# A hybrid encoder block in float32: order of the first transfers, place of the sums of squares, and order of the VectorE queue into the second pair of the first projection

### What does this kernel compute?

```python
def swiglu(x, w_in, w_out):
    g, u = jnp.split(x @ w_in, 2, axis=-1)
    return (jax.nn.silu(g) * u) @ w_out

# D_MODEL 1024, SEQ 1024, D_FF 2752, float32
x = x + 0.5 * swiglu(rmsnorm(x, norm_ffn1[l]), ffn1_w_in[l], ffn1_w_out[l])   # the change acts here
h = rmsnorm(x, norm_mix[l])
... # retention branch and windowed attention branch, gated and merged, projected by w_out
x = x + merged @ w_out[l]
x = x + 0.5 * swiglu(rmsnorm(x, norm_ffn2[l]), ffn2_w_in[l], ffn2_w_out[l])
return rmsnorm(x, norm_final)
```

### What was edited?

Five things change, all in the first feed-forward block. (1) All eight blocks of x are put on the DMA queue ahead of the weights `st_b` of pair 0 and of the tail's weights; before, three of them stood behind those. The split of `st_b` moves from behind the fifth block to behind the eighth on ScalarE and VectorE, and two squares move one place ahead. (2) The second half of the matmuls that sum the squares moves from between the two passes of `first_unit` into the second pass, ahead of its third block, and the column sums move from behind its third to behind its fifth block. (3) The spread of the inverse roots moves from the second pass into `tail_unit`, behind its first block. (4) On VectorE the last two splits of pair 2's weights move ahead of the combinations of quarter 0 and the order of pair 2's first steps changes; on the DMA queue the load of pair 3's `st_b` moves ahead of the five stores of quarter 0. (5) On GpSimd `scale_second` moves ahead of a sum of weights late in the block.

```diff
--- before.py
+++ after.py
@@ -680,8 +680,11 @@
                 store_first(0)
                 sp.wait_ge(lo1, 10)
                 load_wa(3)
+                sp.wait_ge(lo1, 12)
+                load_wb(3)
                 store_rest(0)
-                for J in range(2, NP - 3):
+                pair_in(2, 1, False, second=False)
+                for J in range(3, NP - 3):
                     pair_in(J, J // 2, J % 2 == 1)
                 sp.wait_ge(tlo, 4)
                 for m in (0, 4, 5):
@@ -725,12 +728,10 @@
 
             load_x(XO[0])
             load_wa(0)
-            for m in XO[1:5]:
+            for m in XO[1:]:
                 load_x(m)
             load_wb(0)
             sp.dma_start(stage[:, :, :], wtail.rearrange("p (k j) -> p k j", k=KT)).then_inc(wtail_loaded, 16)
-            for m in XO[5:]:
-                load_x(m)
             ffn()
 
             def load_tile(t):
@@ -931,14 +932,13 @@
                         first_rows(0)
                     mm = first_tile(t, 0)
                 mm.then_inc(first_up, 1)
-                first_rows(1)
                 for t in range(KT):
+                    if t == 2:
+                        first_rows(1)
                     mm = first_tile(t, 1)
-                    if t == 2:
+                    if t == 4:
                         pe.wait_ge(rows_copied, 1)
                         column_sums(3, 0, of_rstd).then_inc(first_total, 1)
-                    if t == 6:
-                        spread(1, 3)
                 mm.then_inc(prod1, NPROD)
 
             def tail_unit():
@@ -947,6 +947,8 @@
                 pe.wait_ge(wlo_done, 1)
                 for k in range(KT):
                     mm = k_step((6, 7), k, tw, a_hi, a_lo, P, k == 0, k == KT - 1)
+                    if k == 0:
+                        spread(1, 3)
                 mm.then_inc(unit_done, 1)
 
             def ffn():
@@ -1650,7 +1652,7 @@
             act.dma_start(par[:, :], params).then_inc(par_loaded, 16)
             act.dma_start(col[:, :], cols).then_inc(const_loaded, 16)
             act.dma_start(ident, ident_in).then_inc(const_loaded, 16)
-            SQUARED_AT = {1: (0,), 3: (1,), 5: (2,), 6: (3,), 7: (4, 5, 6, 7)}
+            SQUARED_AT = {1: (0,), 2: (1,), 4: (2,), 6: (3,), 7: (4, 5, 6, 7)}
 
             def square(t):
                 act.activation(sq1[t], two(x[:, XO[t], :]), ACT.Square).then_inc(sq_done, 1)
@@ -1669,7 +1671,7 @@
                 if t == 0:
                     act.wait_ge(wa_loaded, 16)
                     high1(0)
-                if t == 4:
+                if t == 7:
                     act.wait_ge(wb_loaded, 16)
                     act.activation(hi_b[:, 0:3:2, :], st_b[:, 2:5:2, :], ACT.Copy).then_inc(hi1, 3)
                 for done in SQUARED_AT.get(t, ()):
@@ -1995,21 +1997,16 @@
                 dve.tensor_tensor(lo, f32(lo) if copied is None else copied, f32(moving(t_hi, a_hi, r, ks)), ALU.subtract
                                   ).then_inc(klo, 1)
 
-            def pair_in(J, before, set_at, odd, Q, read_first=False):
+            def pair_in(J, before, set_at, odd, Q):
                 nxt = J + 1
                 c21(before, 3 - set_at)
                 low1(J, 2)
                 low1(J, 3)
                 product_left(before, 1 if odd else 0, Q)
                 c11(J, set_at)
-                if read_first:
-                    c22(J, set_at)
-                    weight_sums(nxt)
-                    low1(nxt, 0)
-                else:
-                    weight_sums(nxt)
-                    low1(nxt, 0)
-                    c22(J, set_at)
+                weight_sums(nxt)
+                low1(nxt, 0)
+                c22(J, set_at)
                 low1(nxt, 1)
                 c12(J, set_at)
                 product_right(J, 0 if odd else 1, Q + 1 if odd else Q)
@@ -2028,8 +2025,8 @@
                                   ).then_inc(lo2_done, 1)
                 combo_low(0, 2)
                 c12(J, set_at, to=ps[:, set_at + 2, :])
+                c21(J, set_at)
                 combo_low(0, 3)
-                c21(J, set_at)
 
             def add_read(s, n, bank, m, part):
 
@@ -2160,6 +2157,8 @@
                 weight_sums(second)
                 low1(second, 1)
                 c12(nxt, 3, u2_0)
+                low1(second, 2)
+                low1(second, 3)
                 dve.wait_ge(tail_b, 1)
                 dve.wait_ge(b_stored[3], was_stored(Q0, 3, 0))
                 dve.tensor_tensor(t1_at, b12, b11, ALU.subtract).then_inc(craw, 1)
@@ -2168,7 +2167,15 @@
                 dve.wait_ge(b1_done, 1)
                 third_combo(Q0)
                 product_right(nxt, 0, 1)
-                pair_in(2, 1, 0, False, 1, read_first=True)
+                c21(nxt, 3)
+                product_left(nxt, 0, 1)
+                c11(second, 0)
+                low1(3, 0)
+                c22(second, 0)
+                weight_sums(3)
+                low1(3, 1)
+                c12(second, 0)
+                product_right(second, 1, 1)
                 pair_in(3, 2, 3, True, 1)
                 for J in range(4, NP - 1):
                     pair_in(J, J - 1, 3 * (J % 2), J % 2 == 1, J // 2)
@@ -2192,7 +2199,7 @@
                 a_low(0, m, t)
                 if t == 0:
                     low1(0, 0)
-                elif t == 4:
+                elif t == 7:
                     dve.wait_ge(hi1, 4)
                     dve.tensor_tensor(lo_b[:, 0:3:2, :], st_b[:, 2:5:2, :], f32(hi_b[:, 0:3:2, :]), ALU.subtract).then_inc(lo1, 3)
             for k in range(K4):
@@ -2614,8 +2621,8 @@
                 pair_in(third, NP - 4, False, before)
                 scale_first(third)
                 combos(second, True, before)
+                scale_second(second)
                 weight_sums2(1)
-                scale_second(second)
                 scale_first(second)
                 combos(last, False, Q)
                 weight_sums2(0)
```

### What did one profiled run look like?

One profiled execution on the slowest core, in us unless ns is written; L12 is line 12 of the kernel. 1 busy time (PEld: TensorE's weight loads), 2 busy tenths in 40 slices (PEclk: granted clock), 3 DMA queues, 4 the chain that ended last, 5 costly groups with the idle time before them and its releaser, 6 DMA issues.

```text
span 945.0 us, 10920 instructions; the slowest of 8 cores (937.2 to 945.0 us)
## 1 busy us (share of the span) xinstructions
PE 915.4 (97%) x4153; PEld 747.6 (79%) x4153; DVE 665.5 (70%) x748; ACT 452.5 (48%) x534; POOL 325.7 (34%) x236
## 2 busy tenths in 40 slices
PE   4999999999999999999999999999999999999996
PEld 2688788888888888887778888888988878878885
DVE  3877766666666566666977676748966638689885
ACT  5743333333333333334546556535824435669664
POOL 0123344434434354265787777782000000000000
PEclk9999999999999999999999999999999999999999
DMA  8015324323243234437844526413813255999993
GB/s 256 37 50 157 107 89 123 123 67 123 78 135 101 89 104 134 141 101 227 306 146 177 202 68 212 140 40 129 274 67 134 61 202 186 323 307 310 325 310 113
DMA packets 73379, 148.17 MB, mean 157 GB/s; under 512 B 5232, under 2 KB 37104, under 8 KB 68464
## 3 DMA queue, kind: packets, MB, share of 16 engines
q1 hardware_dynamic: 61008, 135.07, 44.4%
q10 hardware_dynamic: 12320, 12.42, 4.4%
HBM read 126.76 MB, written 20.71 MB: 156 GB/s over the span
## 4 chain that ended last, share of the span: by engine, by line
PE 80%; DVE 4%; DMA 2%; POOL 2%; issue 1%; ACT 1%; ACTq 0%; SPq 0%; DVEq 0%
PE ps L821 53%; PE ps L994 24%; DMA low_plain<-w 1%; POOL lo L2596 1%; PE ps L1020 1%; PE ps L1069 1%; DMA st_b<-win 1%; DVE x L2039 1%; DVE a_lo L1995 0%; DVE t_lo L1995 0%; PE ps L1003 0%; ACT hi L1462 0%; PE ps L1077 0%; DVE lo_b L1930 0%; PE ps L1152 0%
## 5 line engine op out<-in xcount | busy, mean ns | idle before, releaser
L2039 DVE SCALAR_TENSOR_TENSOR x<-ps,x 128x512 f32<-128x512 f32 x140 | 94.3, 687 | 52.5 <-PE ps L821 51.4
L994 PE MATMUL ps<-wt_part,a_hi 128*128 128x512 f32 (+1 forms) x392 | 117.5, 380 | 0.0
L2535 POOL TENSOR_TENSOR gb<-gb,rstd 128x512 f32<-128x512 f32 x20 | 43.2, 2159 | 127.7 <-DVE gb L1958 127.7
L1884 DVE TENSOR_TENSOR wt_part<-wt_raw,wt_part 128x2048 fp32r<-128x2048 f32 (+1 forms) x36 | 80.7, 2255 | 5.5 <-ACT wt_part L1368 5.3
L994 PEld LDWEIGHTS ps<-wt_part,a_hi 128*128 128x128 f32 x392 | 71.1, 188 | 13.7 <-issue 1.1
L994 PE MATMUL ps<-wt_part,a_lo 128*128 128x512 f32 (+1 forms) x200 | 75.4, 377 | 0.0
L1368 ACT ACTIVATE wt_part<-wt_raw 128x2048 fp32r<-128x2048 f32 (+1 forms) x36 | 67.3, 1890 | 15.0 <-DMA wt_raw<-w 11.4
L821 PE MATMUL ps<-t_hi,hi 128*128 128x512 f32 x176 | 69.9, 397 | 4.2 <-DVE x L2039 3.6
L821 PE MATMUL ps<-t_lo,hi 128*128 128x512 f32 x176 | 69.0, 392 | 0.0
L821 PE MATMUL ps<-t_hi,lo 128*128 128x512 f32 x176 | 69.0, 392 | 0.0
L821 PE MATMUL ps<-a_hi,hi_a 128*128 128x512 f32 x160 | 62.3, 390 | 1.4 <-DVE lo_a L1930 1.4
(11 more groups left out here) (388 smaller groups left out, 2310.8 us busy)
## 6 DMA issues: line engine op xcount, KB each, us to landing
wt_raw<-w SPq DMA_DIRECT2D x38, 1024.0 KB, 9.4
st_a<-win SPq DMA_DIRECT2D x21, 512.0 KB, 3.7
st_b<-win SPq DMA_DIRECT2D x21, 512.0 KB, 5.0
b_spill<-diff SPq DMA_DIRECT2D x41, 256.0 KB, 4.8
t_lo<-b_spill SPq DMA_DIRECT2D x20, 512.0 KB, 7.2
low_plain<-w SPq DMA_DIRECT2D x10, 1024.0 KB, 7.9
high_plain<-w SPq DMA_DIRECT2D x9, 1024.0 KB, 15.9
b_spill<-rawv SPq DMA_DIRECT2D x33, 256.0 KB, 5.0
```

Of the source, the lines that this page charges most:

```text
L994: mm = pe.matmul(to if units[b] < SOLID_UNITS else two(to), left[a], columns(units[b], start, n)[rows], start=first and part == 0, stop=la ...
L1884: dve.tensor_tensor(like(low_of(t), high), like(raw_tile, high), f32(like(high, raw_tile)), ALU.subtract).then_inc(tile_lo, 1)
L2039: dve.scalar_tensor_tensor(out=x[:, m, part], in0=ps[:, bank, :], scalar=0.5, in1=x[:, m, part], op0=ALU.mult, op1=ALU.add).then_inc(xacc, 1)
L2535: pool.tensor_tensor(gb[:, R], gb[:, R], rstd[:, R], ALU.mult).then_inc(g2_scaled, 1)
```

### What were the times without the change?

| what | value |
|---|---|
| time, median of 3 executions | 965.98 us (964.69 to 984.94) |
| the profiled execution's own time | 946.84 us |
| its span, slowest core (5) | 945.0 us (cores 937.2 to 945.0) |
| TensorE busy in the span | 915.4 us, 97% |
| VectorE busy | 665.5 us, 70% |
| ScalarE busy | 452.5 us, 48% |
| GpSimd busy | 325.7 us, 34% |
| chain that ended last | 80% TensorE, 4% VectorE, 2% DMA |

### What was predicted before the run?

TensorE, busy 97% of the span, was taken as the bound, with only idle time in the first 120 us to win: 4.5 + 1.4 = 5.9 us, less about 0.5, so 965.98 - 5.4 = 960.6 us, range 955 to 967 us.

### What happened to the run time?

Run time went up by 1.4%.

| | before | changed |
|---|---|---|
| median of 8 executions | 966.13 us | 960.25 us |
| lowest, highest | 963.5, 986.91 us | 958.98, 1038.5 us |
| profiled execution | 946.84 us | 959.81 us |

By the medians the changed kernel is 5.9 us (0.6%) faster. The ratio taken over undisturbed executions alone is 1.0144, 95% interval 1.0114 to 1.0173, 1.4% slower: of before that is only the profiled execution, with all eight cores at full clock, while every execution of the changed kernel had a stretch at a lower granted clock on some core.

What follows compares the result with a forecast made beforehand.

Steps and rivals of the forecast that it cites:

- the base: Whole kernel: 965.98 us taken as its time before the change, from which 5.4 us was subtracted.
- The wait for x: First pass: TensorE idles 3.78 us; 1 MB queued ahead of three x blocks costs 3.8 us; pair 1 starts 4.5 us earlier.
- ScalarE would become the next limit: First pass: ScalarE, busy 7.83 of 9.66 us, lets not all of the 3.8 us through to the last block.
- The squares and the spread: First unit: moving the second row sums into the second pass saves 1 to 1.5 us; the moved spread costs the same.
- the wait for the last squares between the passes: Between the first unit's two passes: TensorE no longer waits for the last squares, put at 1 to 1.5 us.
- The second pair: Second product: VectorE waits 2.08 us for st_b, TensorE 1.40 us for its split; load some 4 us forward wins 1.4 us.
- the 0.5 us that the sum had allowed: Term of the sum: about 0.5 us lost to new small waits, place not given.
- the gain would reach the end whole: Pairs behind the early part: they run without idle time, so none of the gain is lost by the end.
- GpSimd's move: Late in the block on GpSimd: moving `scale_second` ahead of a sum of weights is worth nothing.

### Why the saving was nearly right and the first comparison came out the other way

**What caused the measured outcome.** Two things of opposite sign. The change takes idle time of TensorE out of the first 120 us and makes each core 5.7 us shorter at equal clock (934.0 against 939.7 us at full clock, 955.45 against 961.05 us with one stretch at the low clock). And a stretch of some 160 us at a granted clock of 0.81 instead of 1.00, which comes and goes from execution to execution in either kernel, lengthens a core by 21.4 us. The first ratio, 1.0144, set one execution of before without such a stretch (946.84 us) against executions of the changed kernel with one (959 to 961 us): +21.4 us for the stretch, -7.4 us for the change, 14 us in sum, near the 13 us seen. The 13 us are not what the change does: measured on one chip, before took 943.6 to 946.1 us in six executions without a stretch and the changed kernel 937.6 and 937.9 us in two.

**The step that failed: the base.** The prediction took 5.4 us from 965.98 us, as if that were the one time of this kernel. The table of times had the profiled execution at 946.84 us, 19 us lower, and no term of the sum, no rival and no chance spoke of these 19 us. In the later series, where every core's clock is known, such a gap is one stretch at the low clock on the slowest core (945.15 against 964.0 us). So the forecast of a faster kernel came out for the medians and not in the first ratio, whose base was the 946.84 us. The saving it gave was nearly right, 5.4 us against 5.3 to 7.4 us measured. That the time of 960.6 us lies beside the median of 960.25 us is luck in part: it needs one stretch in the typical execution of both kernels, which the prediction did not reckon with. And a range of 955 to 967 us holds only executions with exactly one stretch; without one the changed kernel takes 937.6 us, with more than one it took 980 us and up.

**The wait for x.** The prediction held that 1 MB ahead of three blocks of x cost up to 3.8 us and that pair 1 would start 4.5 us earlier. On the core it was read from pair 1 moved from 60.07 to 54.39 us, 5.7 us, of which 0.65 us is an earlier first matmul; in a later series of both kernels on one chip the median over eight cores moved from 58.8 to 54.6 us, 4.2 us. The run with the load order alone bears the mechanism out: from the first matmul to pair 1 it took 45.4 us, against 47.2 us before (on another chip), and TensorE's longest wait there for a low part of x was 1.0 us. That ScalarE would become the next limit hardly showed: on the core read it was busy without a gap, but TensorE's waits for low parts of x, which VectorE makes from ScalarE's high parts, were 1.5 us in all at most on the cores of the changed kernel.

What the prediction left out is that this idle time also lowered the granted clock behind it. Of 24 cores in three profiled executions with the old start, 12 had such a dip. Their longest wait for a low part of x was 2.0 to 4.4 us, that of the others 0.5 to 2.0 us. From the first matmul to pair 1 the cores with the dip took a median of 50.0 us and those without 46.9 us; with the new start none of the 28 cores outside the long stretch had a dip there, and they took a median of 43.9 us. So the new start is worth 6.1 us on one half of the cores and 3.0 us on the other, and the forecast of 4.5 us, read from one core with the dip, lies between them. On a core of before that had waited 3.32 us the granted clock fell to half (1.2 GHz) and came back to full (2.4 GHz) some 7 us later; two matmuls of 128x512 started every 0.85 us at half clock (24.88, 25.73) and every 0.46 us at full clock (31.08, 31.54). Timeline of that core of the kernel before:

```profile
23.86 1.22 PE L913 MATMUL ps<-a_hi,hi_a 128*128 128x512 f32 x2 [3.32 <-DVE a_lo L1903]
24.88 1.05 PE L913 MATMUL ps<-a_lo,hi_a 128*128 128x512 f32 x2
25.73 1.05 PE L913 MATMUL ps<-a_hi,lo_a 128*128 128x512 f32 x2
...
31.08 0.62 PE L913 MATMUL ps<-a_hi,lo_a 128*128 128x512 f32 x2
31.54 0.62 PE L913 MATMUL ps<-a_hi,hi_a 128*128 128x512 f32 x2
```

and its busy time by stretch (the clock is the third number from the end):

```profile
24.00:28.00 4.00, 4.00 (x14) 2.08 (x18) 2.18 (x2) 4.00 (x6) 0.00 (x0) 0.50 0.33 129
30.00:32.00 2.00, 2.00 (x13) 1.61 (x10) 1.97 (x3) 2.00 (x4) 0.00 (x0) 1.00 0.00 0
```

This goes with the larger gain of the slowest core (7.4 us) than of the median one (5.7 us): in five of the six executions of before at full clock the slowest core had a mean clock of 0.993 to 0.995, which points to dips of this kind, and over all 17 the 44 cores at 0.990 to 0.997 have a median span of 941.8 us against 936.9 us for the 60 at 0.998 or more. Of the changed kernel 32 of 34 such cores have 0.998 or more (median 933.95 us). Where in the span the dips of executions without a profile lay is not on record.

**The squares and the spread.** The prediction put the wait for the last squares between the passes at 1 to 1.5 us. It measured 1.1 us on the 12 cores of the old start without the dip (those with it show no such wait) and 1.21 us on a core with only the load order changed; moving the sums and the spread together was worth 1.6 us (45.4 to 43.8 us, on different chips). What the spread costs in its new place was not measured by itself.

**The second pair.** The prediction gave 1.4 us for the earlier load and splits, with the load of pair 3's `st_b` some 4 us forward. It came 2.0 us forward (issued 26.0 instead of 28.1 us behind the start of pair 1), which was enough: VectorE's wait for it was gone. In place, pair 1 to the second weights went from 382.0 to 380.8 us, 1.2 us, so the size held. It had been treated as independent of the start, and it is not: with the start changed alone this stage took 383.5 us, as TensorE came earlier to the same wait for the split made of that load and stood longer in it, 2.1 instead of 0.5 us on one core; on three of the eight cores the granted clock dipped behind this wait as well. Behind an earlier start the new order is worth 2.7 us (383.5 to 380.8), and without it nearly half of the gain from the start (1.5 of 3.3 us) is given back. New waits of TensorE for ScalarE's copy of a product (0.2 to 0.8 us at full clock) appear on five of twelve cores, on two of them above the 0.5 us that the sum had allowed.

**The rest.** That the gain would reach the end whole held as far as can be told: from the second weights to the end both kernels take 497.5 us in the executions compared, where single cores differ by 4 us. GpSimd's move does not show at that resolution; it was not run by itself. Two steps of VectorE in the last pair also change places, which the list of changes and the prediction passed over. That does not show either: the stage that ends with the exchange took 380.8 us with it and, with the order into pairs 2 and 3 alone, without it.

**What stays open.** What brings the low clock about was not found. It comes to neighbouring cores together, in either kernel, and its share depends on the chip (24% of core pairs of before on one, 77% on another). On the latter it was 96% for the changed kernel (27 of 28) and for the one with the load order alone (23 of 24), against 34 of 44 for before; on the former 29% against 24%. That a denser start adds to it is not shown and not excluded.

### To carry to other kernels

Before a gain is taken from a median, compare the profiled execution's own time with it and look at the clock of every core: a gap of 19 us with the clock at 0.99 in the profile says that the median holds something the profile does not, and two kernels are then compared core by core at equal clock. When a wait early in a pipeline is removed, look for the next wait of the same kind behind it: the earlier start arrives there sooner, and a load that was 0.5 us late can become 2 us late. Put first on the DMA queue what the first pass needs in full, and weights of the second pass behind it.

### What did the runs show of the hardware?

After waits of 2.0 to 4.4 us for a low part of x the granted clock fell to half for 3 to 7 us; on 12 of 24 cores with the old start this made the way to pair 1 a median of 50.0 instead of 46.9 us.

A granted clock of 0.81 is a level of its own in these traces: 154 matmuls of 128x512 started in 40 us against 178 at 1.00 (0.260 against 0.225 us each), for some 160 us, on two neighbouring cores at a time, while others of the same die kept 1.00. A matmul so takes 16% longer, less than the 23% that the clock alone would make (1 / 0.81).

The Trainium skill ("TensorE: Matmul & The Clock Gate", part 1, on the clock gate) states that a peak-current limit can hold a whole die at 13/16 of full clock, 81.2%, while dense matmuls go on. The level agrees with the 0.81 of the traces. The extent does not: here cores 2 and 3 had it and cores 0 and 1 of the same die did not, and it ended after some 160 us though TensorE stayed busy (40.00 of 40.00 us at 0.81, and again at 1.00 behind it); the measurement decides.
